# Output projection in unsplit fp32 in place of three split fp32r products

## What was changed

`w_out` and the transposed merged rows are used as they are, in fp32: one product per 128 rows of the sum where there were three. ScalarE's rounding of the four pieces of `w_out` and VectorE's subtraction for them are gone, and so is VectorE's rest of the merged rows; ScalarE's copy of the transposed rows out of PSUM, with the factor 0.5, stays, now to fp32. TensorE waits for the pieces themselves instead of their copies. The order of the work on TensorE is the same.

```diff
@@ -252,11 +251,7 @@
         hn_hi = over("hn_hi", "ring", [P, KC, T], skip=8192 * (NRAW + NHI))
         hn_lo = over("hn_lo", "hnT", [P, KC, T])
 
-        m_hi = over("m_hi", "hnT", [P, KC, T])
-        m_lo = over("m_lo", "oall", [P, KC, T])
-        wo_hi = [over("wo_hi0", "zx", [P, 2048]), over("wo_hi1", "zx", [P, 2048], skip=8192),
-                 over("wo_hi2", "ty", [P, 2048], skip=8192), over("wo_hi3", "ring", [P, 2048], skip=8192 * (NRAW + NHI))]
-        wo_lo = [over(f"wo_lo{i}", "ring", [P, 2048], skip=8192 * (NRAW + i)) for i in range(4)]
+        mT = over("mT", "oall", [P, KC, T], F32)
         gather_hi = over("gather_hi", "gt", [P, NT, D], skip=16384)
         gather_lo = over("gather_lo", "gt", [P, NT, D], skip=24576)
         onehot = over("onehot", "oall", [P, NT, PAIRS])
@@ -860,14 +855,13 @@
                     def w_out_half(g, t, n):
 
                         for half in range(2):
-                            i = 2 * n + half
-                            for part, (x, w) in enumerate(((m_hi, wo_hi), (m_lo, wo_hi), (m_hi, wo_lo))):
-                                if part != 1:
-                                    pe.wait_ge(S["wo_lo" if part else "wo_hi"], i + 1)
-                                for k in range(4):
-                                    m = pe.matmul(g[:, n, :], x[:, 4 * half + k, t * P:(t + 1) * P],
-                                                  w[i][:, 512 * k:512 * (k + 1)], start=(half == part == k == 0),
-                                                  stop=(half == 1 and part == 2 and k == 3))
+                            q = PIECE[("wo", n, half)]
+                            if not t:
+                                landed(pe, q, l)
+                            for k in range(4):
+                                m = pe.matmul(g[:, n, :], mT[:, 4 * half + k, t * P:(t + 1) * P],
+                                              piece[PLACE[q]][:, 512 * k:512 * (k + 1)], start=(half == k == 0),
+                                              stop=(half == 1 and k == 3))
                         return m
 
                     def hn2_T(t):
@@ -1183,16 +1177,12 @@
                         gate_units(1)
                         round_due()
                     T_out(("o", 2), oT[:, 2].rearrange("p c t -> p (c t)"))
-                    for i in range(4):
-                        q = PIECE[("wo", 0, 0)] + i
-                        landed(act, q, l)
-                        act.activation(wo_hi[i][:, :], piece[PLACE[q]], ACT.Copy).then_inc(S["wo_hi"], 1)
                     for t in range(NT):
                         for q in range(2):
-                            bank, _ = T_ready(act, ("m", t, q))
-                            act.activation(m_hi[:, 4 * q:4 * q + 4, t * P:(t + 1) * P],
+                            bank, done = T_ready(act, ("m", t, q))
+                            act.activation(mT[:, 4 * q:4 * q + 4, t * P:(t + 1) * P],
                                            bank.rearrange("p (k t) -> p k t", k=4), ACT.Copy, scale=0.5)\
-                                .then_inc(S["m_hi"], 1)
+                                .then_inc(done, 1)
 
                     act.activation(spare, ones[:, 0:1], ACT.Sqrt)
                     for t in range(NT):
@@ -1540,25 +1530,7 @@
 
                     dve.wait_ge(S["gate_out"], len(GATES))
 
-                    def merged_rest(t):
-
-                        for q in range(2):
-                            bank, done = T_ready(dve, ("m", t, q))
-                            dve.wait_ge(S["m_hi"], 2 * t + q + 1)
-                            at = (slice(None), slice(4 * q, 4 * q + 4), slice(t * P, (t + 1) * P))
-                            STT(out=m_lo[at], in0=bank.rearrange("p (k t) -> p k t", k=4), scalar=0.5,
-                                in1=m_hi[at].bitcast(F32), op0=ALU.mult, op1=ALU.subtract).then_inc(done, 1)
-
-                    def w_out_rest(i):
-                        dve.wait_ge(S["wo_hi"], i + 1)
-                        TT(wo_lo[i][:, :], piece[NRAW + i], wo_hi[i][:, :].bitcast(F32), ALU.subtract)\
-                            .then_inc(S["wo_lo"], 1)
-
                     for k, (t, n, i2) in enumerate(MG):
-                        if k in (2, 4):
-                            w_out_rest(k // 2 - 1)
-                        if k == 6:
-                            merged_rest(0)
                         g, done = G_ready(dve, ("mg", t, n, i2))
                         o = merged[:, t, 512 * n:512 * n + 512]
                         for j in range(2):
@@ -1573,9 +1545,6 @@
                                     dve.wait_ge(done, G_AT[("mg", t, n, i2)] // 2 + 1)
                                 else:
                                     link(m)
-                    w_out_rest(2)
-                    w_out_rest(3)
-                    merged_rest(1)
                     for t in range(NT):
                         if t:
                             dve.wait_ge(S["small2"], 16 * 8)
```

More of the change, by code:

```diff
@@ L189 @@
     "sm", "exp", "sink", "sinkexp", "pv", "oc",
-    "wo_hi", "wo_lo", "m_hi",
     "h",
```

## The computation

```python
for l in range(DEPTH):
    hn = rms_norm(h, attn_norm[l])
    ...
    merged = jnp.zeros_like(h)
    for i, o in enumerate((o_a, o_b, o_c, o_d)):
        gate = jax.nn.sigmoid((hn @ w_gate[l, i]).astype(jnp.float32)).astype(h.dtype)
        merged = merged + gate * (o.reshape(B, S, MIX_WIDTH) @ w_branch[l, i])
    h = h + merged @ w_out[l]
    h = h + hier_moe(rms_norm(h, ffn_norm[l]), ...)
return rms_norm(h, final_norm)
```

## Baseline

| | before |
|---|---|
| median of runs | 2008.72 us |
| span of the profiled execution | 2008.1 us |
| TensorE products, busy | 1887.3 us (94%) |
| VectorE, busy | 1333.3 us (66%) |
| ScalarE, busy | 1045.2 us (52%) |
| output projection's products in the trace | 192 (64 of each of the three kinds) |
| branch products' records in the trace, plain fp32 | 128, for 64 products |

### Its profile

The page is one execution under the profiler, slowest core; times in us unless marked ns, Lnnn a source line. Parts: engine busy times, 40 slices in busy tenths (PEclk is TensorE's granted clock), DMA queues, the critical chain, the costliest instruction groups (busy, mean ns, idle before and its releaser), DMA issues. The chain is left out here.

```text
span 2008.1 us, 30264 instructions
## 1 busy us (share of the span) xinstructions
PE 1887.3 (94%) x10500; PEld 1575.1 (78%) x10500; DVE 1333.3 (66%) x1455; ACT 1045.2 (52%) x1266; POOL 6.3 (0%) x18
## 2 busy tenths in 40 slices
PE   5989998899999999999879899969999999999996
PEld 4756866688888888888667578558888888888884
DVE  3443756777777777777343548657777777777772
ACT  3533542466566666666234344316666656666661
POOL 0000000000000000000000000000000000000000
PEclk8997998899999999999979979979999999999998
DMA  5542340789988898989235423309988988988870
GB/s 157 197 129 100 127 149 0 286 333 339 338 331 337 335 337 335 334 336 340 81 108 186 145 81 126 126 0 362 339 337 333 338 340 331 337 337 335 337 289 22
DMA packets 107729, 488.44 MB, mean 243 GB/s; under 512 B 16594, under 2 KB 24850, under 8 KB 58515
## 3 DMA queue, kind: packets, MB, share of 16 engines
q1 hardware_dynamic: 107666, 487.62, 65.6%
HBM read 486.54 MB, written 1.05 MB: 243 GB/s over the span
## 5 line engine op out<-in xcount | busy, mean ns | idle before, releaser
L1696 DVE TENSOR_TENSOR w_lo<-ring,w_hi 128x2048 fp32r<-128x2048 f32 x256 | 584.6, 2291 | 76.0 <-ACT w_hi L1217 70.7
L1217 ACT ACTIVATE w_hi<-ring 128x2048 fp32r<-128x2048 f32 x256 | 487.8, 1906 | 5.0 <-DMA ring<-in_moe_w_gate 3.4
L987 PEld LDWEIGHTS psG<-hn,ring 128*128 128x128 f32 x4096 | 476.6, 192 | 13.9 <-issue 3.3
L987 PE MATMUL psG<-hn,ring 128*128 128x128 f32 x4096 | 478.0, 275 | 2.2 <-issue 2.2
L1248 ACT ACTIVATE ty<-psG 128x512 f32 x128 | 77.0, 601 | 389.4 <-PE psG L987 389.4
L953 PE MATMUL psT<-w_hi,x_hi 128*128 128x512 f32 x1024 | 269.7, 405 | 5.8 <-ACT x_hi L1212 5.8
L953 PE MATMUL psT<-w_lo,x_hi 128*128 128x512 f32 x1024 | 269.0, 404 | 0.0
L953 PE MATMUL psT<-w_hi,x_lo 128*128 128x512 f32 x1024 | 258.5, 395 | 0.4 <-DVE x_lo L1689 0.4
L1689 DVE TENSOR_TENSOR x_lo<-zx,x_hi 128x1024 fp32r<-128x1024 f32 x128 | 156.7, 1225 | 128.0 <-ACT x_hi L1212 124.7
L953 PEld LDWEIGHTS psT<-w_hi,x_lo 128*128 128x128 f32 x1024 | 193.0, 189 | 45.3 <-DVE x_lo L1689 1.3
L953 PEld LDWEIGHTS psT<-w_hi,x_hi 128*128 128x128 f32 x1024 | 183.8, 189 | 40.3 <-issue 6.2
(11 more groups left out here) (284 smaller groups left out, 1755.6 us busy)
## 6 DMA issues: line engine op xcount, KB each, us to landing
ring<-in_moe_w_gate SPq DMA_DIRECT2D x128, 1024.0 KB, 7.0
ring<-in_moe_w_up SPq DMA_DIRECT2D x128, 1024.0 KB, 9.0
ring<-in_moe_w_down SPq DMA_DIRECT2D x128, 1024.0 KB, 4.8
ring<-in_w_gate SPq DMA_DIRECT2D x32, 1024.0 KB, 5.3
ring<-in_w_in SPq DMA_DIRECT2D x20, 1024.0 KB, 5.1
ring<-in_w_branch SPq DMA_DIRECT2D x8, 1024.0 KB, 4.9
ring<-in_w_out SPq DMA_DIRECT2D x8, 1024.0 KB, 10.5
ring<-in_nsa_w_k SPq DMA_DIRECT2D x4, 1024.0 KB, 5.4
```

The source lines that it names most:

```text
L987: m = pe.matmul(psG[:, j2, k // 4, BLK * (k % 4):BLK * (k % 4 + 1)], w[:, j, P * k:P * (k + 1)], hidT[:, j2, j, :], start=(j == 0), stop=( ...
L1217: act.activation(w_hi[j2][:, k], eslot[j3][:, 2048 * k:2048 * (k + 1)].rearrange("p (k n) -> p k n", k=KC), ACT.Copy).then_inc(S["whi"], 1)
L1696: TT(w_lo[j3][:, k], w, w_hi[j2][:, k].bitcast(F32), ALU.subtract).then_inc(S["wlo"], 1)
```

## Timing with the edit

The edit cost 0.64% of the run time.

The changed kernel takes 2022.37 us (median of 4 runs, 2020.20 to 2023.39), beside 2009.45 us for the kernel before in the same comparison: 12.9 us more, a ratio of 1.0064 with an interval of 1.005 to 1.0079. It is slower. In a second comparison, with five runs against nine, it took 2022.15 us beside 2009.66 us: 12.5 us more, 1.0067 (1.0054 to 1.0081). The profiled execution of the changed kernel was its fastest, with a span of 2018.2 us, 10.1 us over that of the kernel before; the timed medians, and not these two executions, say how much was lost.

A forecast was written before the change was run, and what follows sets the result against it. The prediction took TensorE's run of products as the limit: 2008.7 us before, plus 10.6 us for two layers' unsplit projection, less about 0.5 us for switches that go away, gives 2018.8 us, between 2015.5 and 2021.0.

The forecast's parts named there:

- the term that made up the whole sum: Output projection on TensorE: unsplit fp32 products take 5.3 us more per layer, 10.6 us for two layers.
- The limit is TensorE, and what leaves ScalarE and VectorE is worth nothing.: Branch products and projection: TensorE busy 38.00 of 38.00 us; copies removed from ScalarE and VectorE were given no gain.
- Three split products cost 0.229 us each, an unsplit one two records of 0.427 us.: Projection, per layer: 96 split products at 0.229 us, 22.0 us, become 64 records at 0.427 us, 27.3 us.
- the changes between split and unsplit products that go away: On TensorE: fewer switches between split and unsplit products save about 0.5 us, taken off the 10.6 us.
- Behind the projection everything keeps its length and only moves later.: Stages after the projection: the forecast sum gave them no change in length, only the projection's delay.
- The strongest way to the other side: Behind the projection: fewer stalls and less reduced clock save 4 to 5 us a layer, about 2010.5 us; within 0.2% chance 0.06.

## Afterwards

### Why the prediction was right about the projection and missed the time

The forecast was 2018.8 us, 10.1 us over the time before, in the range 2015.5 to 2021.0; measured were 2022.37 us, 12.9 us more. The direction was right, and so was the term that made up the whole sum. The measured time lies 1.4 us above the range. Of the 3.6 us between forecast and measurement 0.7 is the base: the kernel before took 2009.45 us in the comparison, and the forecast started from 2008.7.

*The limit is TensorE, and what leaves ScalarE and VectorE is worth nothing.* Right. In the trace after, VectorE is busy 22.3 us less and ScalarE 15.2 us less, while TensorE is busy without a hole through the branch products and the projection. With the copies of ScalarE and VectorE put back beside the unsplit products the kernel took 2023.4 us and not 2022.15, within the scatter of its runs (2021.4 to 2026.0), and the projection 29.3 us as without them.

*Three split products cost 0.229 us each, an unsplit one two records of 0.427 us.* Right. The projection, up to the router's first product, went from 24.23 to 29.28 us in the second layer and from 24.23 to 29.27 us in the first, 10.1 us together, the very figure of the forecast. That the two agree to the tenth is partly luck. The forecast had worked out 10.6 us and taken off 0.5 for the changes between split and unsplit products that go away, and no run shows such a saving: the pause ahead of the first projection load was 0.51 us before and is 0.59 after. The 10.6 came of laying TensorE's busy run from weight load to weight load (24.03 us); from product to product it is 24.23, and the same working gives 27.3 us for 64 records, 2.02 for two groups of transposes, less 24.23: 5.1 us a layer.

The Trainium skill (FP8 and Floating Point Precision, TensorE Precision Notes) counts four passes through the array for true FP32; the trace shows two records of an unsplit product and no passes. Two records of 0.427 us are 0.854 us for the unsplit product, and three split ones of 0.229 us are 0.69 us: the ratio is 1.24 and not the 4 to 3 that a count of passes would give if a split product were one pass; a split product takes 0.27 of an unsplit one. With more unsplit products the price held: 16 more a layer lengthened the stage by 13.8 us.

*Behind the projection everything keeps its length and only moves later.* This is the step that failed: the sum has no term for the stages behind the projection, put them at nothing without a reason, and 2.4 us of the loss lie there, all of it in the stage from the last expert product to the first scatter product of each layer, 8.2 us long before. The change makes TensorE's program shorter by 66 instructions in the body of the layer loop (96 split products are 192 loads and products, 32 unsplit ones 128; the other two wait for and clear semaphores), and so later instructions move against the 16 KB blocks in which code is loaded. Behind the last expert TensorE jumps over the expert blocks that are not used. In the kernel before, a load of 16 KB had begun 1.9 us ahead of the last expert product, and the slowest branch took 0.43 us; in the changed kernel it began behind that product, and the branch took 1.74 us. The first transpose came after 2.52 us of idle time and not after 1.70. In the second layer a stretch of 3.4 us at half the clock followed, in the middle of these transposes. In the second trace of the changed kernel this stage took 9.0 us in the first layer and 9.8 in the second where it took 8.2 in each, 2.4 us together, and 10.1 + 2.4 = 12.5 us is what the second comparison measured.

**The main cause.** The kernel is slower because the projection's products on TensorE, which is the limit in that stage, take 10.1 us longer in fp32 than as three split fp32r products; a further 2.4 us come from a late load of TensorE's own instructions behind the experts, which the shorter program brought about. Both are shown, the first by times and traces, the second by the traces of the stage more than by the times. With 66 instructions that compute nothing put back into TensorE's program, in an idle stretch far from that place, the changed kernel took 10.6 us more than the kernel before and not 12.5; the late branch and the slow stretch were gone, and both stages were back at 8.2 us. With 190 such instructions the split kernel, whose products were untouched, got the late branch in both layers (2.09 and 1.56 us) and stages of 10.2 and 10.0 us. With split products that lengthened the run by 5.5 us a layer the kernel took 12.1 us more and had no late branch, and with 16 more unsplit products a layer, which bring back the 64 instructions, it had none either. In all, the first transpose waited 2.3 to 2.8 us in the eight stages with a late load and 1.70 or 1.71 us in the eight without.

*The strongest way to the other side.* It named a gain of 4 to 5 us a layer from stalls and reduced clock behind the projection. Nothing of the kind showed up: from the last projection product to the first product that gathers the tokens for the experts it is 28.6 and 28.3 us in the two traces of the changed kernel and 28.4 us before, first layer.

What stays open is a few tenths of a microsecond: 12.9 us in the first comparison against 12.5 in the second, less than single executions differ. Why the clock fell behind the long wait in the second layer and not in the first, for the same wait of 2.5 us, the runs do not tell. The stretch of 3.4 us at 1.2 GHz came at this place only with the late load, in five of eight stages that have it; with the 190 instructions put into the split kernel it came in the first layer too (mean clock 0.83). That TensorE's code stands otherwise to the blocks of 16 KB is inferred from the counts (66 fewer and 190 more bring the late load; the count of before, 66 put back, 48 more in the split kernel and 64 put back as products do not) and not read from addresses.

### What to carry to other kernels

Replacing split fp32r products by unsplit fp32 cost time here, where TensorE was the limit; it could pay where the engines that do the splitting are the limit, which no run here shows. Count records of the same shape in the trace, two of 0.427 us against three of 0.229 us here, and look at which engine is busy without a hole. A change to the number of instructions of TensorE in a program with loops and jumps can add time at a jump far from the change, here 0.6 to 2.0 us at each of two jumps. Before such a surplus is explained by the change itself, look for a branch that is a microsecond longer than the same branch of the kernel before, with a load of instructions under it, and try the same kernel with some idle instructions more. Compare the stage and not the whole time alone, and compare times only with the kernel before of the same comparison.

### What was not expected of the hardware

With the late load the branch behind the experts took TensorE 1.56 to 2.09 us where the slowest at that place otherwise took 0.42 to 0.44 us; the load itself, 16 KB, took 0.93 to 1.24 us. The first transpose came only 0.6 to 1.1 us later for it, as without a late load it waits 1.70 us anyway. The view of the waits gave this time to ScalarE's queue, whose record stands 0.9 us ahead of the first transpose in the changed kernel.

Instructions that only raise a semaphore followed one another on TensorE every 0.151 us. 104 of them, some 15.7 us, lengthened its idle time from 5.94 to 11.76 us and not by their whole length, as the first ran while the router's products were still being worked off; 66 of them, some 10.0 us, fitted in there without lengthening it (5.95 us idle, as without them).
